# The order of the gate and up products within a unit of a SwiGLU stage

**Profiler page.** One profiled execution on the slowest core, in us unless ns is written; L12 is line 12 of the kernel. 1 busy time (PEld: TensorE's weight loads), 2 busy tenths in 40 slices (PEclk: granted clock), 3 DMA queues, 4 the chain that ended last, 5 costly groups with the idle time before them and its releaser, 6 DMA issues.

```text
span 1302.0 us, 26228 instructions
## 1 busy us (share of the span) xinstructions
PE 1282.0 (98%) x10520; PEld 1261.0 (97%) x10520; DVE 914.5 (70%) x1621; ACT 597.7 (46%) x835; POOL 42.8 (3%) x57
## 2 busy tenths in 40 slices
PE   7999999999999999999999999999999999999999
PEld 6999999999998999999999999999999989999999
DVE  6777656876668977775567775578666688777756
ACT  5444443543445544443444444455334555444443
POOL 0000001101000000000000000001010000000000
PEclk9999999999999999999999999999999999999999
DMA  7455756423333645545545556544223435555554
GB/s 264 157 183 179 264 193 248 172 72 104 123 113 113 212 163 194 185 171 199 203 154 189 189 182 241 194 163 152 76 80 122 138 130 197 190 177 180 191 197 162
DMA packets 34052, 221.87 MB, mean 170 GB/s; under 512 B 4416, under 2 KB 5760, under 8 KB 8608
## 3 DMA queue, kind: packets, MB, share of 16 engines
q1 hardware_dynamic: 29088, 205.19, 44.7%
q10 hardware_dynamic: 4672, 13.45, 2.9%
q0 software_dynamic: 224, 2.28, 0.4%
HBM read 214.69 MB, written 8.49 MB: 171 GB/s over the span
## 4 chain that ended last, share of the span: by engine, by line
PE 90%; DVE 6%; ACT 2%; issue 1%; DMA 1%; POOL 0%; DVEq 0%; SPq 0%; ACTq 0%; POOLq 0%
PE bank L334 27%; PE bank L335 26%; PE bank L336 26%; DVE wlo L315 2%; PE bank L1087 1%; PE bank L1018 1%; PE bank L1106 1%; PE bank L1663 1%; DVE cv L855 1%; PE bank L930 1%; ACT whi L310 1%; PE bank L673 0%; DMA x<-xT 0%; PE bank L1573 0%; DMA raw<-stream 0%
## 5 line engine op out<-in xcount | busy, mean ns | idle before, releaser
L334 PE MATMUL bank<-xh,whi 128*128 128x264 f32 x2032 | 594.7, 293 | 10.9 <-DVE xl L2514 8.9
L335 PE MATMUL bank<-xl,whi 128*128 128x264 f32 x2032 | 577.0, 284 | 0.0
L336 PE MATMUL bank<-xh,wlo 128*128 128x264 f32 x2032 | 576.6, 284 | 0.0
L315 DVE TENSOR_TENSOR wlo<-raw,whi 128x2048 fp32r<-128x2048 f32 (+2 forms) x248 | 437.3, 1769 | 32.8 <-ACT whi L310 31.5
L334 PEld LDWEIGHTS bank<-xh,whi 128*128 128x128 f32 x2032 | 384.1, 189 | 16.5 <-DVE wlo L2507 8.9
L335 PEld LDWEIGHTS bank<-xl,whi 128*128 128x128 f32 x2032 | 384.5, 189 | 0.1
L336 PEld LDWEIGHTS bank<-xh,wlo 128*128 128x128 f32 x2032 | 382.2, 188 | 0.0
L310 ACT CAST whi<-raw 128x2048 fp32r<-128x2048 f32 (+1 forms) x191 | 354.9, 1859 | 30.7 <-PE bank L336 25.8
L334 PE MATMUL bank<-hh,whi 128*128 128x264 f32 x704 | 200.3, 285 | 0.0
L336 PE MATMUL bank<-hh,wlo 128*128 128x264 f32 x704 | 199.9, 284 | 0.0
L335 PE MATMUL bank<-hl,whi 128*128 128x264 f32 x704 | 198.7, 282 | 0.0
(11 more groups left out here) (398 smaller groups left out, 1382.6 us busy)
## 6 DMA issues: line engine op xcount, KB each, us to landing
raw<-stream SPq DMA_DIRECT2D x193, 1024.0 KB, 4.9
states<-states ACTq DMA_DIRECT2D x4, 1024.0 KB, 5.1
out_dns<-states ACTq DMA_DIRECT2D x8, 512.0 KB, 3.6
con<-consts ACTq DMA_DIRECT2D x1, 1057.0 KB, 4.9
raw<-stream SPq DMA_DIRECT2D x2, 512.0 KB, 6.6
kc<-kct ACTq DMA_DIRECT2D x2, 512.0 KB, 6.6
vc<-vct ACTq DMA_DIRECT2D x2, 512.0 KB, 8.5
out_ks<-kcache POOLq DMA_DIRECT2D x2, 508.0 KB, 4.0
```

Of the source, the lines that this page charges most:

```text
L315: return nc.vector.tensor_tensor(slot(wlo, r, lo, hi), slot(raw, r, lo, hi), slot(whi, r, lo, hi).bitcast(F32), ALU.subtract)
L334: nc.tensor.matmul(out, wh, mh, start=start, stop=False)
L335: nc.tensor.matmul(out, wh, ml, start=False, stop=False)
L336: return nc.tensor.matmul(out, wl, mh, start=False, stop=stop)
```

**Starting point.**

| what | value |
|---|---|
| time, median of 3 runs | 1305.18 us (1304.06 to 1305.57) |
| span of the profiled execution | 1302.0 us |
| TensorE matmul busy | 1282.0 us, 98% of the span |
| VectorE busy | 914.5 us, 70% |
| ScalarE busy | 597.7 us, 46% |
| chain that ended last, share of TensorE | 90% |
| L334, L335, L336 in that chain | 27%, 26%, 26% |
| TensorE waiting for `xl` of the first unit (L2514) | 8.9 us, once |
| TensorE waiting for `wlo` (L315) | 1.7 us, once |
| granted TensorE clock | 9 tenths or more in all 40 slices |

**Task.**

```python
D_MODEL, D_FF = 1024, 2816

def swiglu_ffn(x, w_gate_up, w_down):
    g, u = jnp.split(x @ w_gate_up, 2, axis=-1)
    return (jax.nn.silu(g) * u) @ w_down

# per layer
h = x + 0.5 * swiglu_ffn(rms_norm(x, ffn1_norm), ffn1_w_gate_up, ffn1_w_down)
...
y = h + 0.5 * swiglu_ffn(rms_norm(h, ffn2_norm), ffn2_w_gate_up, ffn2_w_down)
```

**Modification.** In every unit but the first of a stage, one loop over the eight tiles of the model dimension forms a gate product and then an up product, so the two sums grow in turn in their two banks. The first unit of a stage keeps its two loops. In the second unit the three small matmuls of `pe_spread` stand before the fifth tile. In the very first stage the second unit (`f == 1`) waits for all of its weights before its first matmul.

```diff
--- before.py
+++ after.py
@@ -421,18 +421,27 @@
                 else:
                     wait_unit(L, u0 + f)
                 nc.tensor.wait_ge(glu_free.sem, glu_free.at(L, ph * FT + f + 1 - RING))
-                for k in range(KT):
-                    if first:
+                if first:
+                    for k in range(KT):
                         nc.tensor.wait_ge(xl_done.sem, xl_done.at(L, 8 * n - 8 + k + 1))
-                    mm = product(bg[:, 0:N], r, k, tile_of(xh, k), tile_of(xl, k), k == 0, k == KT - 1)
-                mm.then_inc(gate_ready.sem, 1)
+                        mm = product(bg[:, 0:N], r, k, tile_of(xh, k), tile_of(xl, k), k == 0, k == KT - 1)
+                    mm.then_inc(gate_ready.sem, 1)
+                    if cold:
+                        wait_unit(L, u0 + f)
+                    else:
+                        pe_sums(L, n)
+                    for k in range(KT):
+                        mm = product(bu[:, 0:N], r, KT + k, tile_of(xh, k), tile_of(xl, k), k == 0, k == KT - 1)
+                    mm.then_inc(w_used.sem, 1)
+                    return
                 if cold and isinstance(f, int) and f < 2:
                     wait_unit(L, u0 + f)
-                elif first:
-                    pe_sums(L, n)
-                if second:
-                    pe_spread(L, n)
                 for k in range(KT):
+                    if second and k == KT // 2:
+                        pe_spread(L, n)
+                    gate = product(bg[:, 0:N], r, k, tile_of(xh, k), tile_of(xl, k), k == 0, k == KT - 1)
+                    if k == KT - 1:
+                        gate.then_inc(gate_ready.sem, 1)
                     mm = product(bu[:, 0:N], r, KT + k, tile_of(xh, k), tile_of(xl, k), k == 0, k == KT - 1)
                 mm.then_inc(w_used.sem, 1)
```

**Estimate beforehand.** TensorE was taken to bound the kernel, its matmuls filling 98% of the span. Bank switching at nothing and VectorE's later chain at 0 summed to no change: 1305.2 us, with a range of 1301.5 to 1310.

**Effect.** The edit hardly moved the run time (+0.45%).

The changed kernel took 1309.98 us (median; 1309.84 to 1311.58), the kernel before 1305.27 us (1304.06 to 1305.57) beside it. The ratio is 1.0045, with a 95% interval from 1.0033 to 1.0057: slower, by 4 to 7 us. The profiled spans are 1308.0 and 1302.0 us, 6.0 us apart.

A forecast was written before the change was run, and what follows sets the result against it.

The forecast's parts named there:

- What the change alters: Gate and up stage, 84 of 88 units: all 48 matmuls kept; only bank changes and the gate sum's completion time altered.
- Bank changes at no cost: TensorE's output bank changes every three matmuls instead of 24; paces of 120.8 and 121.2 ns compared, so switching given nothing.
- VectorE's later chain at no cost: VectorE's chain begins later, its 4.8 us cycle inside 5.80; split ends 1.3 us before needed, off TensorE's path: adds 0.
- The rival, 20 ns for each bank change: TensorE, 84 units: 20 ns for each of 14 more switches, 24 us, ending at 1329 us; chance of slower 0.17.

**Why the prediction of no change was wrong.**

The main cause: the change makes TensorE read the activation tiles in another order, and with the addresses at which they lie that order runs at 122.5 ns a matmul instead of 120.8. A steady unit of 48 matmuls takes 5.88 us instead of 5.80. Over the four stages that hold such units this adds 5.9 us, of the 6.0 between the profiled spans (1308.0 against 1302.0). With the changed order of operands alone, banks and signals as before, a unit took 5.88 us and the kernel 1309.98 us, the same as with the whole change.

Point by point:

- **What the change alters** was where it failed. The prediction named two things, the bank changes and the later gate signal, and took it that the same 48 matmuls take the same 5.80 us. A third was left out, and so put at nothing without a reason. Before, TensorE's moving operand, the activation tile that is multiplied by the loaded weights, goes from tile 0 to tile 7 twice; after, each tile is read for gate and up before the next. That missing term, 0.08 us a unit, is the whole result. The time of 1309.98 us lies just inside the range of 1301.5 to 1310 by luck: no term of the sum leads there.
- **Bank changes at no cost** was right. The reason given for it was too weak, though: it compared the down stage, which changes bank every 66 matmuls and runs at 121.2 ns, with the 120.8 of the gate and up stage. Even the rival's 20 ns for a bank change would part the two by only 20/24 - 20/66 = 0.5 ns, and with the second and third matmul of every product exchanged, banks as before, the pace of the down stage alone moved by 0.8 ns. What shows it is a run with 15 bank changes inside a unit and operands in the order of before: a unit took 5.80 us.
- **VectorE's later chain at no cost** was right. VectorE's split of a unit's weights was forecast to end 1.3 us before the unit that needs it; the trace shows 1.48. With the gate signal alone given late the kernel took 1303.68 us against 1303.7 beside it.
- **The rival, 20 ns for each bank change**, had the right sign, but the wrong cause and a price four times the loss: 24 us forecast, 6.0 us of span measured. It was read from an excess of 0.02 us in 24 matmuls over a pace of 120 ns that no row shows. The distances between starts vary from 116 to 129 ns all through a unit, the one at the bank change is an ordinary 122, and the series stayed the same when banks alternated.

That the addresses of the activations count is shown by a kernel in which they alone lie elsewhere, the high and low half of each tile side by side: a unit took 5.84 us in the order of before and 5.85 in the changed order. Some causes are ruled out. It is not which weight tile is read: with one weight tile for all products a unit still takes 5.80 us, and with the changed order and neighbouring weight tiles read one after the other still 5.88. It is not the repeat of a tile as such: with one activation tile for all products a unit takes 5.82 us, or 5.76 in the first stage. And the changed order is not slower in itself: with the low halves of the activations, and all that is stored behind them, 64 bytes further on, a unit takes 5.84 us in the changed order and 5.85 in the order of before, and with 256 columns 5.65 against 5.68. Why the pace depends on the sequence of start addresses stays open; no run here shows it.

The Trainium skill, page "TensorE: Matmul & The Clock Gate", section "Back-to-back issue gap", gives the gap between isolated matmuls of a warm engine as the columns divided by 2.4 GHz, plus 2.5 ns; for 264 columns that is an estimated 112.5 ns. The section itself sets this apart from a stream in which every matmul has a weight load, as here, and it says nothing of the address of the operands. The trace shows a longer pace than the formula: at a granted clock of 1.00, 120.8 ns before and 122.5 after, and the measurement decides.

**What to carry to other kernels.**

Where TensorE is busy without a gap, compare matmuls per stretch and not busy shares: here both kernels show 100%, and one issues 994 matmuls in 120 us where the other issues 980. A reordering that keeps every instruction is not neutral for that reason; the order in which moving operands are read, with the place and length of their tiles, was worth 1.4% of a unit here (5.88 us against 5.80), and its sign could not be told without a run. Such a gain or loss belongs to a layout: moving one activation buffer, and all that is stored behind it, by 32 bytes made the faster order lose 0.04 us a unit and the slower one gain 0.03.

**What the runs showed of the hardware that was not expected.**

- The pace of matmuls of one shape depends on the sequence in which the tiles of the moving operand are read and on where they lie: over the orders and placements tried, 48 matmuls of 264 columns took 5.76 to 5.88 us.
- The pace repeats: three units take 17.40 us in the kernel before, with the gate signal late, and with banks in turn alike, though VectorE's work lies elsewhere in the unit in the last two.
- The same sequence of activation addresses can run at two paces: with one activation tile for all products a unit took 5.76 us in the first stage, where the distances between starts alternate between 117 and 123 ns, and 5.82 in the third, where they repeat every five matmuls.
- Neither the weight tile read nor the number of bank changes had an effect on the pace: a unit took 5.80 us with one weight tile for all products, and with 15 bank changes inside it instead of one.
